# Delta rule, groups 0 and 1: decays of group 1 three slots later, its taps ahead of the last wait, group 0's gate and state ahead of and amid the turning of queries and keys

### What does this kernel compute?

```python
def gdn_branch(x, w_in, conv_w, a_log, dt_bias, norm_g):
    h = x @ w_in
    qkv = causal_conv_silu(h[..., :CONV_CH], conv_w)          # four taps
    q, k, v = ...                                             # 24 value heads of 128, 12 query/key heads
    q = q * lax.rsqrt(jnp.sum(jnp.square(q), -1, keepdims=True) + NORM_EPS)   # k too
    o = gated_delta_rule(q, k, v, g, beta)
    o = o * lax.rsqrt(jnp.mean(jnp.square(o), -1, keepdims=True) + NORM_EPS) * norm_g
    return o.reshape(B, S, TOK_WIDTH), mq, z                  # then times silu(z), then @ w_out

def step(state, inp):                                         # of gated_delta_rule, over chunks
    u_i, w_i, qk_i, q_i, k_i, gl_i = inp
    v_new = u_i - w_i @ state
    out = q_i @ state + qk_i @ v_new
    state = state * gl_i + k_i.T @ v_new
    return state, out
```

### What does the change do?

On ScalarE the decays of group 1 (eight Abs, one Exp) are computed at step 11, after group 0's state is copied and its first outputs are squared, and no longer at step 8. On VectorE the copies of group 1's taps move from the start of its body to the end of group 0's mid part, ahead of the wait for vn0. The product of group 0's first outputs with their gate moves ahead of the turning of group 1's queries and keys, and the update with the state (`gdn_state`) moves from behind the turning to between its two halves. The groups from 2 on run the same list as before.

```diff
@@ ScalarE, gdn_steps
-                if n == (11 if is_first(g) else 8 if isinstance(g, int) and g == 1 else 4):
+                if n == (11 if is_first(g) or isinstance(g, int) and g == 1 else 4):
@@ VectorE, gdn_mid
                 adds(3)
+                if isinstance(g, int) and g == 0:
+                    gdn_taps(1)
                 copied("gdn", "vn0", g)
@@ VectorE, gdn_layer_body
                 if second:
-                    gdn_taps(g)
+                    gdn_gate(0)
                     dve.drain()
-                elif not first:
-                    gdn_sum(g - 1)
-                if not second:
+                else:
+                    if not first:
+                        gdn_sum(g - 1)
                     gdn_group(g)
                     gdn_taps(g)
@@
                 queries_and_keys((0, 1))
                 if second:
-                    gdn_gate(g - 1)
+                    gdn_state(0)
                 queries_and_keys((2, 3))
                 dve.drain().then_inc(wide_taken, 2)
                 if first:
                     gdn_decay(g)
                 if second:
-                    gdn_state(g - 1)
                     gdn_sum(g - 1)
                     gdn_group(g)
```

### What did one profiled run look like?

How to read it: one execution, slowest core, us unless ns; L and a number is a source line. 1 busy time by engine, 2 the same in 40 slices (tenths; PEclk the granted TensorE clock), 3 DMA queues, 4 the chain that set the end, 5 groups by cost and what they waited for, 6 DMA issues and landing times.

```text
span 2781.0 us, 38752 instructions
## 1 busy us (share of the span) xinstructions
PE 2744.8 (99%) x12719; PEld 2281.9 (82%) x12719; DVE 1308.0 (47%) x2723; ACT 1379.9 (50%) x1843; POOL 2342.7 (84%) x1831
## 2 busy tenths in 40 slices
PE   9999999999999999999999999999999999999998
PEld 7888888888888877888888887888878888888886
DVE  5232234224662666757758465546353323233234
ACT  4444444444444655655755545555445444444444
POOL 8988898888888857877778787888789999999997
PEclk9999999999999999999999999999999999999999
DMA  8555555555565534545445455545555565565553
GB/s 290 194 185 183 185 191 191 183 187 168 180 228 189 182 108 158 168 159 175 152 159 167 152 176 187 180 160 174 194 165 187 193 196 190 188 197 195 196 188 130
DMA packets 284354, 502.67 MB, mean 181 GB/s; under 512 B 18021, under 2 KB 68662, under 8 KB 283190
## 3 DMA queue, kind: packets, MB, share of 16 engines
q1 hardware_dynamic: 275606, 482.55, 53.1%
q10 hardware_dynamic: 8608, 18.24, 1.8%
HBM read 498.61 MB, written 2.12 MB: 180 GB/s over the span
## 4 chain that ended last, share of the span: by engine, by line
POOL 54%; PE 24%; issue 21%; POOLq 1%; DVE 0%; DVEq 0%; ACT 0%
POOL wlo L440 54%; PE acc L496 8%; PE acc L498 8%; PE acc L497 8%; POOLq L438 0%; POOLq L435 0%; DVE x_sb L2508 0%; DVE big L2484 0%; POOLq L440 0%; DVE kv L1914 0%; DVEq L165 0%; ACT small L1502 0%; DVE small L2475 0%; POOL eps_sb L434 0%; POOL ones L432 0%
## 5 line engine op out<-in xcount | busy, mean ns | idle before, releaser
L440 POOL TENSOR_TENSOR wlo<-raw,whi 128x512 fp32r<-128x512 f32 x1824 | 2342.3, 1317 | 421.0 <-ACT whi L1080 404.7
L1080 ACT ACTIVATE whi<-raw 128x1024 fp32r<-128x1024 f32 x910 | 958.1, 1060 | 1078.0 <-PE acc L498 1037.6
L496 PE MATMUL acc<-whi,a_lo 128*128 128x512 f32 x2528 | 1001.0, 396 | 3.4 <-POOL wlo L440 2.5
L498 PE MATMUL acc<-whi,a_hi 128*128 128x512 f32 x2528 | 985.7, 390 | 0.0
L497 PE MATMUL acc<-wlo,a_hi 128*128 128x512 f32 x2528 | 985.2, 390 | 0.0
L496 PEld LDWEIGHTS acc<-whi,a_lo 128*128 128x128 f32 x2528 | 475.8, 188 | 103.9 <-POOL wlo L440 4.7
L498 PEld LDWEIGHTS acc<-whi,a_hi 128*128 128x128 f32 x2528 | 475.1, 188 | 100.3
L497 PEld LDWEIGHTS acc<-wlo,a_hi 128*128 128x128 f32 x2528 | 475.7, 188 | 97.0 <-issue 1.7
L496 PE MATMUL acc<-whi,b_lo 128*128 128x512 f32 x928 | 365.5, 394 | 0.0
L498 PE MATMUL acc<-whi,b_hi 128*128 128x512 f32 x928 | 361.3, 389 | 0.0
L497 PE MATMUL acc<-wlo,b_hi 128*128 128x512 f32 x928 | 361.2, 389 | 0.0
(11 more groups left out here) (306 smaller groups left out, 2013.3 us busy)
## 6 DMA issues: line engine op xcount, KB each, us to landing
raw<-in_w_in_ret SPq DMA_DIRECT2D x176, 512.0 KB, 4.4
raw<-in_w_in_gdn SPq DMA_DIRECT2D x176, 512.0 KB, 4.4
raw<-in_w_out SPq DMA_DIRECT2D x160, 512.0 KB, 4.6
raw<-in_w_mlp_in SPq DMA_DIRECT2D x128, 512.0 KB, 4.4
raw<-in_w_mlp_out SPq DMA_DIRECT2D x128, 512.0 KB, 4.3
raw<-in_w_in SPq DMA_DIRECT2D x80, 512.0 KB, 4.6
raw<-in_w_mem_kv SPq DMA_DIRECT2D x63, 512.0 KB, 4.9
cb<-log_decays ACTq DMA_DIRECT2D x6, 512.0 KB, 5.2
```

The lines of the kernel that those rows point to most:

```text
L440: part = pool.tensor_tensor(wlo[q % 4][:, c], raw_half[:, c], whi[q % 4][:, c].bitcast(f32), ALU.subtract)
L496: pe.matmul(dst, l, w_h, start=start and block == 0, stop=False)
L498: mm = pe.matmul(dst, h, w_h, start=False, stop=stop and block == KB - 1)
L1080: act.activation(whi[q % 4][:, :], raw[j][:, (q % 2) * HALF:(q % 2 + 1) * HALF], ACT.Copy).then_inc(hi_ready, 1)
```

### How long did it take before?

| | |
|---|---|
| median of 3 runs | 2786.6 us (2781.06 to 2787.7) |
| profiled execution | 2782.82 us, span 2781.0 us |
| PE busy | 2744.8 us, 99% |
| POOL / ACT / DVE busy | 2342.7 / 1379.9 / 1308.0 us |
| mean granted TensorE clock | 0.996 |

### What was predicted before the run?

TensorE, busy 2744.8 of 2781.0 us, was taken to bound the kernel. Terms 0.9 + 0.9 + 3.0 + 1.0 + 1.8 = 7.6 us, taken from 2786.6, gave 2779.0 us, range 2773.5 to 2784.5.

### Faster or slower?

The edit hardly moved the run time (-0.24%).

The kernel after takes 2779.71 us (median of 11 runs, 2777.73 to 2780.84), beside 2786.7 us before (11 runs, 2781.06 to 2788.62). The ratio is 0.9976, with a 95% interval of 0.9968 to 0.9984: 7.0 us less between the medians, so the kernel is faster beyond the interval, by about a quarter of a per cent. The gain is not the same all through: between the shortest executions of the two kernels it is 3.3 us (2781.06 to 2777.73), between the longest 7.8 us (2788.62 to 2780.84).

A forecast was written before the change was run, and what follows sets the result against it.

The forecast's parts named there:

- the tail product's wait: TensorE's 1.3 us wait near 1000 us: the product comes about 0.9 us earlier, so 0.9 us of it goes.
- the squares' wait: TensorE's 0.9 us wait for group 0's squared first outputs: the gate runs near 1002 instead of 1008.5 us, so it goes.
- the state's wait: TensorE's 3.0 us wait for the state update: this runs near 1007 instead of 1013.3 us, wanted near 1009, so it goes.
- the slow stretch: Behind the 3.0 us wait, at granted clock 0.68: full speed returns, winning 1.0 us on vn1, 1.8 on nine large matmuls.
- The taps: Group 1's six copies on VectorE: 3.5 us at the new place too, from 995.9 to near 999.4 us.
- The placed squares: TensorE's 2.9 us wait for them stays: VectorE's list from o1, about 33 us, is unbroken and moves earlier with TensorE.
- the moved decays: Group 1's decays on ScalarE, 4.8 us: they fill idle time and end near 1009 us, before vn1's copy is due.
- The other side: Decays hold ScalarE beyond the copies of vn1 and first taps; TensorE waits some 4 us for o1: 2790 us; slower: 0.05.

### Why was the prediction right, and which of its steps missed?

**The main cause.** TensorE, busy 2744.8 of 2781.0 us, waited for VectorE and ScalarE while group 0's delta rule ended beside group 1's first units. It waited 1.3 us for the tail product (VectorE's scaling of the first tile's new values), 0.9 us for ScalarE's squares of the first outputs, and 3.0 us for VectorE's state update, which the second tile's new values (vn1) need. Behind the last wait the granted clock was 0.68 in a slice of 10 us, so that vn1's eight matmuls took 2.05 instead of 1.05 us. After the change these three waits are gone and vn1 takes 1.05 us. From VectorE's last subtraction in group 0's inverses, ahead of these waits, to the step that takes the second tile's outputs (o1) the trace shows 20.1 us, against 28.6 and 27.5 us in two traces of the kernel before. The second of these is an execution of 2788.4 us, nearer to the median than the first (2782.82 us). Set against it the change takes away 5.2 us of waits and 1.6 us of slow matmuls, together 6.8 of the 7.4 us between 27.5 and 20.1. This is what the measured gain of 7.0 us is made of (2786.7 to 2779.71 us, ratio 0.9976, interval 0.9968 to 0.9984).

**The sum, near in part by luck.** The forecast was 7.6 us less: 0.9 and 0.9 us for the tail product's wait and the squares' wait, 3.0 us for the state's wait, and 1.0 and 1.8 us for vn1 and nine large matmuls at half clock. That gave 2779.0 us; the medians gave 7.0 us and 2779.71 us, inside the range. The chance of 0.50 for within 0.3% of before was the largest, and that is where it fell. Two terms were off in opposite directions: the tail product's wait brought 1.3 instead of 0.9 us, and the slow stretch brought 2.7 us against the shorter execution of before but 1.6 instead of 2.8 us against the longer one. The slow stretch had been sized from the shorter execution, while the sum was taken from a median of 2786.6 us.

**Waits for the state and for the squares.** Said: the product of the first outputs with their gate would run near 1002 us and the state update near 1007 us, so both waits go. Measured: 1002.34 and 1007.09 us; both went.

**The slow stretch.** Said: with the 3.0 us wait, half clock for vn1 and nine large matmuls goes too, 2.8 us. Measured: the granted clock, 0.50 in 1015 to 1020 us before (the 1.2 GHz level), is 1.00 in 1010 to 1020 us after. From vn1's start to o1's start it was 6.46 us before (1014.53 to 1020.99) and is 3.76 us after (1009.40 to 1013.16): 2.7 us. In the longer execution of before it was 5.32 us (1015.48 to 1020.80), so only 1.6 us went there. That the clock fell after a wait and came back under steady matmuls is what the Trainium skill, "TensorE: Matmul & The Clock Gate", part 1, describes: the clock is gated by how busy the array has been. By that rule the trace agrees, with matmuls starting 0.43 us apart behind the 3.0 us wait and 0.23 us apart in a full stretch.

**The taps, mis-sized.** Said: the six small copies of group 1's taps take 3.5 us at their new place too, so 0.9 of the 1.3 us wait for the tail product goes. Measured: 0.37 us and five times about 0.16 us, all done by 997.4 us; the whole 1.3 us went. The step that failed was to carry a duration from a place where GpSimd was busy (four subtractions in 4.98 us without a gap, copies of up to 1.27 us) to one where it was all but idle. The place in VectorE's list is not what counts: with only ScalarE's decays moved, the copies stood at their old place but met an idle GpSimd, and took 0.16 to 0.17 us each; with only gate and state moved they met the same four subtractions as before and again took up to 1.27 us.

**The placed squares, where the argument failed and the total did not.** Said: the 2.9 us wait for the placed squares (small diagonal blocks that VectorE lays out for TensorE, ahead of group 1's inverses) stays, since VectorE's list from o1 on is unbroken and moves as a whole. In the profiled execution after the change the wait is 5.9 us, and the list takes 35.8 instead of 32.8 us. The list is unbroken, but its length is not fixed: small products of 128x4 elements take 0.15 or 1.3 us. A second profiled execution of the unchanged kernel, 2788.4 us long, had the same 5.9 us and the same 35.8 us as the kernel after. So the longer wait is no price of the change: it is in executions of both kernels. Like against like, 7.4 us were won ahead of o1, and the spans differ by 7.9 us. That the total held is luck here: the 3.0 us more stand on both sides and cancel. Moving three such products of group 1 behind the placed squares brought this wait from 5.9 to 2.9 us and the time to 2776.54 us (ratio to before 0.9958, interval 0.9944 to 0.9971). At 0.15 us each they would have been worth 0.5 us. Since 2.4 us of the 3.0 came back as a wait further on, most of what was won is the half clock behind the old wait: the product of the placed squares took 1.13 us instead of 2.07.

**One cost, three cures.** The prediction gave the moved decays, gate and state update each a term of its own and added them. The runs show that the moves mostly cure the same lateness. With ScalarE's decays moved alone, the kernel took 2779.54 us (ratio 0.9966, interval 0.9952 to 0.9979); with VectorE's three moves and not the decays, 2777.57 us (0.9963, 0.9949 to 0.9977); with the taps alone 2779.7 us (0.9983, 0.9974 to 0.9992); with gate and state alone 2781.11 us (0.9988, 0.9979 to 0.9997). Decays, taps, and gate and state, each moved alone, sum to 0.63%; the whole is 0.24%. The reason is in the waits. The state update was 3.0 us late. The decays moved alone bring the turning of group 1's queries and keys from 4.35 to 1.56 us behind the tail product (the taps then find GpSimd idle) and leave 0.9 us of that wait; the taps moved alone leave 0.8, gate and state moved alone leave 0.3. In each of these runs the clock is 1.00 from 1005 to 1020 us. Whichever comes first takes the wait and the slow stretch behind it, and the next finds little left. The sum of the prediction was safe from this only because it counted each wait once. A price for the decays alone, by the 1.3 us wait that they cause directly, would have missed most of their effect.

**The other side.** The strongest way to a slower kernel, 2790 us, was that the moved decays hold ScalarE beyond its copy of vn1, which o1 needs. It did not come: they ran from 1005.29 to 1010.1 us, the copy from 1010.98 to 1011.56 us, and TensorE's list of waits shows none for that copy.

**Left open.** Why the small products took 0.15 us in one execution of the kernel before and 1.3 us in another, and how often each form comes. Its median was 2787.39 us on one chip and 2783.73 us on another, while the shortest and the longest executions agree (2781.05 to 2788.88 and 2780.91 to 2788.71 us): under 2785 us were 4 of 15 executions on the first and 11 of 21 on the second. So the gain between medians depends on how many short executions the kernel before has. Whether the whole change is slower than its VectorE part alone can't be told: the intervals overlap.

### What carries over to other kernels?

Price a wait once, and then ask how many of the changes would each remove it alone: several moves that mend one late step don't add up. A short VectorE step moved to another place has to be sized by what GpSimd does at the new place, not by its duration at the old one. Before a wait in one trace is called fixed, look at a second execution of the same kernel, above all where the timed runs spread by more than the gain in question (here 2781.06 to 2788.62 us for a gain of 7 us), and take every term of a sum from an execution as long as the median that it is taken from.

### What did the runs show of the hardware?

VectorE's small steps ran in step with GpSimd's subtractions. In an unbroken row of those (12 in 15.00 us, 1.25 us each) the unchanged kernel's products and copies of 128x4 and 128x8 elements took 1.16 to 1.33 us each, six in a row, where the same kind of copy takes 0.16 us with GpSimd idle. Here are three of them in that second execution of the kernel before, and GpSimd's row beside them:

```profile
1044.66 1.17 DVE L2065 COPY scales<-scales 128x4 f32<-128x4 f32 x1
...
1047.14 1.17 DVE L2068 TENSOR_TENSOR scales<-scales 128x8 f32<-128x8 f32 x1
1048.39 1.16 DVE L2070 TENSOR_TENSOR scales<-scales,small 128x4 f32<-128x4 f32 x1
```

```profile
1035.79 15.00 POOL L440 TENSOR_TENSOR wlo<-raw,whi 128x512 fp32r<-128x512 f32 x12 [2.21 <-ACT whi L1080]
```

They end at 1045.83, 1048.31 and 1049.55 us, and the product between the first two ends at 1047.06 us: steps of 1.23 to 1.25 us, the length of one subtraction. The Trainium skill, "SBUF — State Buffer", section "Who interferes with whom", says that a VectorE instruction with two SBUF inputs contends with a GpSimd instruction that reads SBUF, that copies can contend as well, and that whoever comes first holds the shared pair for the whole instruction. The traces agree, with 1.2 to 1.3 us against 0.15 us. Not every small step was held: in the other trace of the kernel before two products of 128x4 took 0.15 us each in the midst of such a row, and of the six taps every second took 0.15 or 0.16 us while the others took 0.93 to 1.27 us.

Two waits of TensorE of the same length, both behind a full stretch of matmuls, were followed by different clocks. Behind 2.95 us in the first trace of the kernel before, the product of the placed squares took 2.07 us and the granted clock was 0.71 in 1055 to 1060 us. Behind 2.93 us, with the three small products moved, the same product took 1.13 us and the clock was 1.00 from 1045 to 1065 us.
